# Prompt loaded in four column quarters, parameters on the Activation queue, and constant products on TensorE at the beginning

**Profile.** The page is one execution under the profiler, slowest core; times in us unless marked ns, Lnnn a source line. Parts: engine busy times, 40 slices in busy tenths (PEclk is TensorE's granted clock), DMA queues, the critical chain, the costliest instruction groups (busy, mean ns, idle before and its releaser), DMA issues.

```text
span 1521.7 us, 27697 instructions
## 1 busy us (share of the span) xinstructions
PE 1496.8 (98%) x10898; PEld 1479.1 (97%) x10898; DVE 967.4 (64%) x1346; ACT 689.7 (45%) x1129; POOL 209.5 (14%) x175
## 2 busy tenths in 40 slices
PE   7999999999999999999999999998999999999998
PEld 7999999999999999999999999998999999999997
DVE  6454577667343688777763438888588877755443
ACT  5344332223343444555553536294553555554433
POOL 0100033333000002111210000503001111210002
PEclk9999999999999999999999999999999999999999
DMA  7322242323222212333332232213212333233211
GB/s 240 105 65 80 73 112 77 95 85 100 83 83 85 70 42 70 111 103 90 88 120 71 97 97 60 80 56 98 69 57 84 84 92 101 83 98 97 86 54 67
DMA packets 170512, 133.55 MB, mean 88 GB/s; under 512 B 4888, under 2 KB 147504, under 8 KB 170292
## 3 DMA queue, kind: packets, MB, share of 16 engines
q1 hardware_dynamic: 168756, 128.30, 28.2%
q0 software_dynamic: 1664, 3.95, 0.9%
HBM read 128.92 MB, written 3.29 MB: 87 GB/s over the span
## 4 chain that ended last, share of the span: by engine, by line
PE 91%; DVE 5%; ACT 1%; issue 1%; DMA 1%; POOL 0%; SPq 0%; POOLq 0%; ACTq 0%; DVEq 0%
PE ps L567 90%; DVE yb L1894 1%; DVE wlo L1484 1%; DVE tmp L1675 0%; DVE hl L1814 0%; DVE wide L2005 0%; DMA wide<-in_x_prompt_dram 0%; DMA stage<-in_ffn_w_in_dram 0%; PE ps L632 0%; DVE wlo L1826 0%; ACT whi L1014 0%; DVE el L1814 0%; POOL xT L2227 0%; DVE wide L1899 0%; ACT yb L1436 0%
## 5 line engine op out<-in xcount | busy, mean ns | idle before, releaser
L567 PE MATMUL ps<-hh,whi 128*128 128x288 f32 x2624 | 643.4, 297 | 6.8 <-issue 3.8
L567 PE MATMUL ps<-hl,whi 128*128 128x288 f32 x2624 | 638.3, 295 | 0.0
L567 PE MATMUL ps<-hh,wlo 128*128 128x288 f32 x2624 | 638.1, 295 | 0.0
L567 PEld LDWEIGHTS ps<-hh,whi 128*128 128x128 f32 x2624 | 447.1, 188 | 9.8 <-issue 4.0
L567 PEld LDWEIGHTS ps<-hh,wlo 128*128 128x128 f32 x2624 | 448.0, 188 | 0.0
L567 PEld LDWEIGHTS ps<-hl,whi 128*128 128x128 f32 x2624 | 448.0, 188 | 0.0
L1014 ACT ACTIVATE whi<-stage 128x1024 fp32r<-128x1024 f32 (+2 forms) x176 | 174.7, 999 | 387.0 <-PE ps L567 381.2
L1484 DVE TENSOR_TENSOR wlo<-stage,whi 128x1024 fp32r<-128x1024 f32 (+2 forms) x176 | 206.6, 1179 | 215.7 <-ACT whi L1014 215.4
L567 PE MATMUL ps<-eh,whi 128*128 128x288 f32 x512 | 151.6, 296 | 1.4 <-DVE wlo L1826 1.4
L567 PE MATMUL ps<-el,whi 128*128 128x288 f32 x512 | 151.1, 295 | 0.0
L567 PE MATMUL ps<-eh,wlo 128*128 128x288 f32 x512 | 150.5, 294 | 0.0
(11 more groups left out here) (196 smaller groups left out, 1548.1 us busy)
## 6 DMA issues: line engine op xcount, KB each, us to landing
stage<-in_ffn_w_in_dram SPq DMA_DIRECT2D x88, 512.0 KB, 4.0
stage<-in_ffn_w_out_dram SPq DMA_DIRECT2D x40, 512.0 KB, 3.9
stage<-in_gm_w_in_dram SPq DMA_DIRECT2D x32, 384.0 KB, 3.5
stage<-in_gm_w_in_dram SPq DMA_DIRECT2D x24, 512.0 KB, 3.9
stage<-in_gm_w_out_dram SPq DMA_DIRECT2D x24, 512.0 KB, 3.8
stage<-in_rg_w_in_dram SPq DMA_DIRECT2D x16, 512.0 KB, 3.9
stage<-in_rg_w_out_dram SPq DMA_DIRECT2D x8, 512.0 KB, 3.9
wide<-in_x_prompt_dram SPq DMA_DIRECT2D x2, 1024.0 KB, 7.4
```

The costliest lines, as they stand in the source:

```text
L567: return pe.matmul(out, w, x, start=start, stop=stop, skip_group_check=more)
```

**Timings so far.**

| quantity | before |
|---|---|
| time, median of 3 runs | 1524.53 us (1522.85 to 1524.96) |
| the profiled execution: its time, its span | 1523.26 us, 1521.7 us |
| TensorE matmul, busy in the span | 1496.8 us (98%) |
| VectorE, ScalarE, GpSimd, busy in the span | 967.4, 689.7, 209.5 us |
| share of the chain that ended last: TensorE, VectorE, DMA | 91%, 5%, 1% |
| TensorE matmul busy in 0 to 5, 5 to 10, 10 to 15, 15 to 20 us | 0.38, 2.32, 3.28, 5.00 us |
| DMA in 5 to 10, 10 to 15, 15 to 20 us | 365, 398, 357 GB/s |

**Computes.**

```python
def rms_norm(x, g):
    y = x * lax.rsqrt(jnp.mean(x * x, axis=-1, keepdims=True) + EPS)
    return y * g

def gmlp_mixer(h, w_in, b_in, ln_g, ln_b, w_s, b_s, w_out):
    z = jax.nn.gelu(h @ w_in + b_in)          # h: (tokens, 1024), w_in: (1024, 6144)
    u, v = jnp.split(z, 2, axis=-1)
    v = layer_norm(v, ln_g, ln_b)
    ...                                        # causal mixing in chunks of 128 tokens, gate by u, @ w_out

def trunk(x, ...):
    for li in range(2):
        hn = rms_norm(x, norm_gains[li][0])
        m = gmlp_mixer(hn, ...) if li == 0 else rglru_mixer(hn, ...)
        x = x + rms_norm(m, g[1])
        x = x + rms_norm(swiglu(rms_norm(x, g[2]), ...), g[3])
```

**Patch.** It moves the two loads of parameters from the queue of SyncE to that of ScalarE. The prompt is loaded in four quarters of its columns, each followed by one load of weights, in place of two halves, each followed by two. On TensorE it adds 12 products of two constant tiles (`ident`, `ones`, 128 columns, f32) ahead of the first transposes, and 14 behind `turn_x(1)`. The parameters' transpose now stands behind those of the sample tokens. `turn_x(k + 2)` moves from ahead of the products of tile k to between its token tiles 2 and 3. On ScalarE and VectorE the first weights are split behind the first tile's `hh` and `hl`, and the others at odd k.

```diff
--- before.py
+++ after.py
@@ -292,7 +292,7 @@
         h_lo = sem("h_lo_ready")
         par1_landed = sem("par1_landed")
         par2_landed = sem("par2_landed")
-        x_landed = [sem("x_landed_first"), sem("x_landed_second")]
+        x_landed = [sem(f"x_landed{q}") for q in range(4)]
         xs_landed = sem("x_sample_landed")
         ws_landed = sem("ws_landed")
         brow_landed = sem("brow_landed")
@@ -453,16 +453,13 @@
                 return w[r0:r0 + nk * P, bass.ds(c0, width)].rearrange("(k p) c -> p k c", p=P)
 
 
-            sp.dma_start(praw1[0:64], norm_gains.rearrange("l i (k p) -> (l i k) p", p=P)).then_inc(par1_landed, 16)
-            sp.dma_start(praw1[64:88], gm_b_in[0, 0:DG].rearrange("(k p) -> k p", p=P)).then_inc(par1_landed, 16)
             sp.dma_start(xin[NC], x_sample.rearrange("b t d -> (b t) d")).then_inc(xs_landed, 16)
             wv = gm_w_in[0]
-            for b in range(2):
-                sp.dma_start(wide[:, 0:NC * D].rearrange("p (c d) -> p c d", c=NC)[:, :, b * D // 2:(b + 1) * D // 2],
-                             x_prompt[0].rearrange("(c p) d -> p c d", p=P)[:, :, b * D // 2:(b + 1) * D // 2])\
-                  .then_inc(x_landed[b], 16)
-                for n in (2 * b, 2 * b + 1):
-                    load(n, rows(wv, 2 * P * n, 2, DG, GW), 2 * GW, GW)
+            for q in range(4):
+                sp.dma_start(wide[:, 0:NC * D].rearrange("p (c d) -> p c d", c=NC)[:, :, q * D // 4:(q + 1) * D // 4],
+                             x_prompt[0].rearrange("(c p) d -> p c d", p=P)[:, :, q * D // 4:(q + 1) * D // 4])\
+                  .then_inc(x_landed[q], 16)
+                load(q, rows(wv, 2 * P * q, 2, DG, GW), 2 * GW, GW)
             sp.dma_start(brow, gm_b_in[0, DG:2 * DG].partition_broadcast(P)).then_inc(brow_landed, 16)
             for j, (v, r) in enumerate(((rg_conv_w[0], 32), (rg_conv_b, 8), (rg_b_a[0], 8), (rg_b_x[0], 8), (rg_lambda, 8))):
                 at = (0, 32, 40, 48, 56)[j]
@@ -614,26 +611,32 @@
                 last.then_inc(pbc_done, 1)
 
 
+            def keep_busy(n):
+
+                for _ in range(n):
+                    mm(ps[:, 3, 0:P], ident[:, :], ones[:, :], True, True)
+
             pe.wait_ge(consts, 3)
-            pe.wait_ge(par1_landed, 32)
-            pe.transpose(ps[:, 0, 0:88], praw1, ident[0:88, 0:88]).then_inc(par1_turned, 1)
-
+            keep_busy(12)
             pe.wait_ge(xs_landed, 16)
             for k in range(KD):
                 last = pe.transpose(ps[:, 7, k * TS:(k + 1) * TS], xin[NC][:, k * P:(k + 1) * P], ident[0:TS, 0:TS])
             last.then_inc(x_turned, 1)
 
             def turn_x(k):
-                if k % 4 == 0:
-                    pe.wait_ge(x_landed[k // 4], 16)
+                if k % 2 == 0:
+                    pe.wait_ge(x_landed[k // 2], 16)
                 if k >= 2:
                     pe.wait_ge(x_ready, k)
                 for c in range(NC):
                     last = pe.transpose(ps[:, 5 + k % 2, c * P:(c + 1) * P], xin[c][:, k * P:(k + 1) * P], ident[:, :])
                 last.then_inc(x_turned, 1)
 
+            pe.wait_ge(par1_landed, 32)
+            pe.transpose(ps[:, 0, 0:88], praw1, ident[0:88, 0:88]).then_inc(par1_turned, 1)
             turn_x(0)
             turn_x(1)
+            keep_busy(14)
 
 
             def v_group(g, first, i=0):
@@ -643,14 +646,14 @@
                     for kk in range(2):
                         k = 2 * j + kk
                         if first:
-                            if k + 2 < KD:
-                                turn_x(k + 2)
                             pe.wait_ge(h_lo, k + 1)
                         wh = whi[:, slot(n), kk * GW:(kk + 1) * GW]
                         wl = wlo[:, slot(n), kk * GW:(kk + 1) * GW]
                         for t in range(NT):
                             if k == KD - 1 and first and t == 1:
                                 token_sums(0)
+                            if first and t == 3 and k + 2 < KD:
+                                turn_x(k + 2)
                             if k == 0 and first and t == 0:
                                 pe.wait_ge(par1_ready, 1)
                             if k == 0 and not first:
@@ -1089,19 +1092,21 @@
                                ACT.Copy).then_inc(a_hi, 1)
 
 
+            act.dma_start(praw1[0:64], norm_gains.rearrange("l i (k p) -> (l i k) p", p=P)).then_inc(par1_landed, 16)
+            act.dma_start(praw1[64:88], gm_b_in[0, 0:DG].rearrange("(k p) -> k p", p=P)).then_inc(par1_landed, 16)
             act.wait_ge(consts, 3)
             act.activation(std_early[:, :], epsc[:, :], ACT.Sqrt)
             act.wait_ge(par1_turned, 1)
             act.activation(par[:, 0:88], ps[:, 0, 0:88], ACT.Copy).then_inc(par1_ready, 1)
-            split_hi(0, 2 * GW)
-            split_hi(1, 2 * GW)
             act.wait_ge(par1_ready, 1)
             for k in range(KD):
                 act.wait_ge(x_ready, k + 2)
                 h_high(k, 0, 0, slice(0, TT))
+                if k == 0:
+                    split_hi(0, 2 * GW)
+                if k % 2:
+                    split_hi(1 + k // 2, 2 * GW)
                 square(0, k)
-                if k in (2, 4, 6):
-                    split_hi(1 + k // 2, 2 * GW)
             split_hi(5, 2 * GW)
 
             act.wait_ge(h_lo, KD)
@@ -1547,14 +1552,16 @@
             x_tile(0)
             dve.wait_ge(par1_ready, 1)
             for k in range(KD):
-                if k + 1 < KD:
+                if k == 0:
+                    x_tile(1)
+                h_low(k, 0, 0, slice(0, TT), k + 1)
+                if k == 0:
+                    split_lo(0, 2 * GW)
+                elif k + 1 < KD:
                     x_tile(k + 1)
-                if k < 2:
-                    split_lo(k, 2 * GW)
-                h_low(k, 0, 0, slice(0, TT), k + 1)
+                if k % 2:
+                    split_lo(1 + k // 2, 2 * GW)
                 add_squares(0, k)
-                if k in (2, 4, 6):
-                    split_lo(1 + k // 2, 2 * GW)
             split_lo(5, 2 * GW)
             rtok_of(0)
             dve.wait_ge(rtok_ready, 1)
```

**Predicted.** The prediction took TensorE, busy for 98% of the span, to bound the kernel. Tile 0 would take 2.63 + 0.44 = 3.07 us and end at 15.7 against 17.17, 1.5 us less: 1523.0 us, between 1520.9 and 1524.8.

**Outcome.** New time over old: 0.9974, so close to no change.

| quantity | before | after |
|---|---|---|
| time, median of 10 runs | 1523.81 us (1522.01 to 1525.54) | 1519.66 us (1518.57 to 1520.16) |
| ratio, 95% interval | | 0.9974 (0.9964 to 0.9983) |
| the profiled execution: its time, its span | 1523.26, 1521.7 us | 1519.62, 1518.1 us |
| TensorE matmul, busy in the span | 1496.8 us (98%) | 1502.0 us (99%) |
| VectorE, ScalarE, GpSimd, busy | 967.4, 689.7, 209.5 us | 967.4, 689.6, 209.3 us |

The kernel is faster by 0.26%, about 4 us. Between the two profiled executions, 3.55 us can be followed instruction by instruction (the spans are 1521.66 and 1518.11 before rounding).

The account below looks back on a forecast made before the run.

Parts of the forecast that it names:

- Only the beginning can change the time: Whole kernel: TensorE works nearly without a gap from 12.5 us, busy 98% of the span; nothing downstream gives back 1.5 us.
- The slow clock cost 1.6 us at the beginning: TensorE, turning tile 2 and tile 0's products: 1.2 GHz instead of 2.4 after idle stretches, costing 1.6 us.
- The 12 constant products end near 7.1 us: TensorE's start: 12 products from 1.97 us, 0.56 us each at the low clock, 0.28 at the high, clock rising about halfway.
- the 14 near 12.7: TensorE, after the transposes end at 8.8 us: 14 more constant products take 3.9 us, until 12.7.
- the filler sets the start: Tile 0's start: the vector chain is ready by about 11.8 us, before the constant products end at 12.7.
- The quarter of the prompt lands sooner: Prompt load at the beginning: a quarter lands by about 6 us, where the first half landed at 8.75.
- The strongest way to slower: Beginning: clock low through all constant products, tile 0 ends about 21.8 us, kernel takes 1529 us; chance of slower 0.05.

**Why the prediction was wrong.**

The measured gain has two causes. Half is the beginning, where TensorE now runs its first real products sooner and at its high clock: 1.81 of the 3.55 us between the profiled executions. Nearly all of the other half, 1.54 us, is a side effect: the 26 constant products made TensorE's program 105 instructions longer, and so moved later fetches of its text off a weight load (1.01 us) and off the last stores (0.53 us). Without that second half the kernel would have taken about 1521.2 us, inside the stated range. The rest of the 3.3 us by which the time lies below the forecast: 0.7 us because ten runs of the kernel before gave 1523.81 where the forecast started from 1524.53, 0.3 us more at the beginning than expected, and 0.8 us that are not settled (see the end of this section).

- **Only the beginning can change the time, and nothing downstream alters that.** This step failed. The forecast treated the 1500 us behind the change as a fixed block that moves along, and so put at nothing whatever else the change altered. It lengthened one engine's program. With 105 instructions of waits added to the kernel before, and no other change, the beginning became 4.95 us later but the end only 3.21; the wait for that weight load was gone. With the changed kernel padded, by 37 products of one column and a few waits, so that its program was exactly 256 instructions longer than before's, VectorE waited 1.28 us for that load again (1.27 before, none in the changed kernel), nothing was gained behind 1058 us, and the last stores took 4.87 us again (4.86 before, 4.31 in the changed kernel). The Trainium skill, "Runtime: NRT & Kernel Launch", section "Instruction fetch mechanics", says that a sequencer refills its memory in blocks of 16 KiB, 256 instructions, over a DMA queue of its own, and calls the cost mostly hidden. The trace agrees with the block (packets of 16,384 bytes, and a shift of 256 that restores the pattern); what was not hidden here is the cost to another transfer, whose reader lost 1.0 us.
- **The slow clock cost 1.6 us at the beginning, and the filler (the constant products) takes that away.** Right in kind. Before, turning tile 2 took 1.12 us and tile 0's products 3.57; after, the turning takes 0.44 and the products start about 0.17 us apart, the pace of the high level (2.4 GHz) and not of the low one (1.2 GHz). The filler alone, added to the kernel before, made its beginning 1.44 us earlier. Taken out of the changed kernel, it cost 0.76 us there (1.81 less 1.05): the first product then started 1.3 us sooner, at 10.81 us, but nine of them took 3.25 us. So the constant products are worth less than the 1.6 us, since they also hold the first product back. Without them the change still gained 1.05 us at the beginning; which of its other parts (the order of turning and splitting, the queue of the parameters, the quarters) gave that was not separated.
- **The 12 constant products end near 7.1 us, the 14 near 12.7, and the filler sets the start.** The 12 ended at 7.44 us, nearly all at the low clock, at 0.45 us each and not 0.56; the 14 took 3.2 us and not 3.9 (0.22 us each, not 0.28). The filler ended together with `wlo`, at about 12.1 us, and the first product started at 12.13; tile 1's first started at 15.32, where tile 0 was forecast to end at 15.7. The end of the 12 is not fixed: in the padded kernel, which starts with the same 12, they ended at 6.32. These errors partly cancelled, which is luck: 1.8 us gained where 1.5 were forecast.
- **The quarter of the prompt lands sooner.** True, but of little worth: without the filler tile 0 was turned from 6.3 us on with no wait for it (8.79 before), and yet with halves put back in the changed kernel only 0.19 us of the beginning were lost, since TensorE was busy with the filler until then.
- **The strongest way to slower, a clock that stays low through all constant products,** did not happen. The second group's records were 0.11 us apart, the first's 0.23, so the clock had risen between them.

The range also left out that the kernel before pays, in an ordinary execution, for waits that any shift of the program can remove or add. Not settled: 0.17 us were gained near 1035 us. All six other kernels show 0.13 to 0.16 us there too, between the 600th and the 688th activation (1038 us), also the one with the layout of before (0.15), so it does not follow the fetches; it may belong to the one profiled execution of before. The medians differ by 4.15 us where the profiled executions differ by 3.6; later medians of the kernel before were 1523.1 to 1523.3, which makes it 3.5 to 3.6.

**What to carry to other kernels.**

Here 105 instructions more on one engine moved all its later fetches of program text, and a DMA wait that was just critical went away a millisecond later; before a microsecond is put down to an edit, compare the two traces instruction by instruction and see where the shift changes. Padding the program with instructions that do no work, and padding it to exactly one fetch block (256 instructions), tells the layout from the edit. Constant products paid here because TensorE would have idled and then met its first critical work at the low clock, and because they ended when the data was ready; data landing earlier brought little while they ran.

**What the runs showed of the hardware.**

- A fetch of 16 KB took 0.9 to 1.2 us as a single packet in the two cases above (1166.52 to 1167.45, 1515.41 to 1516.58 us), and the last 16 or 17 packets of a 0.5 MB load stood until it was over; the load took 3.94 us with it and 2.57 without.
- In the changed kernel padded with 37 products of one column, f32 products of one column were no cheaper than those of 128: their records were 0.112 us apart at the high clock, as those of 128 columns.
- TensorE issued those one-column products without a gap, and yet its clock fell: from about 15.2 us their records were 0.213 us apart. The windows of that run show it in the eighth column (granted clock):

```profile
11.00:15.00 4.00, 4.00 (x39) 4.00 (x37) 0.82 (x1) 1.51 (x3) 0.00 (x0) 1.00 1.13 384
15.00:20.00 5.00, 5.00 (x26) 5.00 (x26) 0.00 (x0) 0.00 (x0) 0.00 (x0) 0.51 1.02 349
```

So the beginning lost 13.4 us against the changed kernel (11.61 + 1.81), where 8.7 were thought the most.

- A wait on a semaphore that had long been reached was dear: added to the kernel before, 27 instructions of two such waits each held TensorE for about 3 us, 0.1 us for each instruction.
